# Head norms moved into the next head's turn, the out projection cut in two halves along its contraction, another order in the opening, and latent evictions between modulated chunks

## The diff under test

Four parts. First, the norm of head h-1 is done in head h's turn: its square, its column sums (`stat`, one 512-column matmul, with the samples' sums in `outs`), its reciprocal (`invert`) and its products (`apply`) stand between the events of head h; head 0's turn is taken out of the loop, which now runs heads 1 to 6. Second, the out projection is cut along its contraction: the 32 tiles of heads 0 to 3 (`first_out`) stand between the levels of the last head, and the 32 tiles of heads 4 to 7 (`second_out`) follow, so each chunk of the residual is updated twice. The weights come as four slots of 512 columns by 4 tiles. Third, in the opening x is issued ahead of the conditioning slabs, the constants and the conditioning vector go on ACT's queue, the level masks wait, the transposes of x precede the first conditioning matmuls, and the scaled halves of x precede its squares. Fourth, the latents' evictions stand between the scaled chunks of the next sub-layer's input.

```diff
-    hgrn = [SLOT, 0, 0, SLOT, 0, 0] + [SLOT, 0, SLOT, 0] * 7 + [0] * 2
...
+    hgrn = [SLOT, 0, 0, SLOT, 0, 0] + [SLOT, 0, SLOT, 0] * 8
...
+def hgrn_events(slab, normed=True):
...
+    ada = lambda j: g("ada", slab + j)
+    norm = lambda kind: g(kind) if normed else []
+    comb = g("comb") if slab == ADA_S - 2 else []
+    return (g("vt") + t(0, 3) + g("level", 0) + t(3, 3) + g("level", 1) + t(6, 3) + g("level", 2) + g("finish", 0)
+            + t(9, 3) + g("level", 3) + t(12, 2) + g("outer", 0) + t(14, 2) + ada(0) + g("level", 4) + g("finish", 1)
+            + norm("square") + t(16, 2) + g("level", 5) + t(18, 2) + g("outer", 1) + t(20, 2) + g("level", 6) + t(22, 2)
+            + norm("stat") + g("level", 7) + t(24, 2) + g("outs", normed) + g("kt") + t(26, 2) + g("state")
+            + t(28, 2) + norm("invert") + g("out") + t(30, 2) + ada(1) + comb + g("finish", 3) + norm("apply") + g("end"))
...
 def last_events():
...
+    t = lambda a, n: [("first_out", a, n)]
+    g = lambda kind, j=0: [(kind, j, 0)]
+    return (g("vt") + t(0, 2) + g("level", 0) + t(2, 2) + g("level", 1) + t(4, 2) + g("level", 2) + t(6, 2)
+            + g("level", 3) + t(8, 2) + g("outer", 0) + t(10, 2) + g("level", 4) + g("square", 1) + t(12, 2) + g("level", 5)
+            + t(14, 2) + g("ada", 2) + g("outer", 1) + t(16, 2) + g("level", 6) + t(18, 2) + g("stat") + g("level", 7)
+            + g("outs", True) + t(20, 2) + g("kt") + t(22, 2) + g("state") + g("invert") + g("out") + g("apply")
+            + t(24, 2) + g("end") + g("square", 2) + t(26, 2) + g("stat") + g("stats") + g("invert") + g("apply", 2) + t(28, 4)
+            + g("ada", 3) + g("comb"))
 
...
 
+            sp.dma_start(xs[:], a["x_sample"].rearrange("b s d -> (b s) d")).then_inc(s_xin, 16)
+            for t in range(4):
+                sp.dma_start(xr[:, t, :], a["x_prompt"][0, t * P:(t + 1) * P, :]).then_inc(s_xin, 16)
...
-                    for t in range(4):
-                        sp.dma_start(xr[:, t, :], a["x_prompt"][0, t * P:(t + 1) * P, :]).then_inc(s_xin, 16)
-                    sp.dma_start(xs[:], a["x_sample"].rearrange("b s d -> (b s) d")).then_inc(s_xin, 16)
             ffn(0, 0, ada_v[0], ADA_FIRST * D)
...
+            turns = [(ada_v[0], 8 * D), (kvada_v, 0), (kvada_v, D), (ada_v[1], 0)]
+            for h in range(1, H):
+                for g in range(2):
+                    hgrn_project(h, 2 * g)
+                    view, col = turns[(h - 1) // 2]
+                    ada(view, col, 2 * ((h - 1) % 2) + g)
             for g in range(2):
-                hgrn_project(7, 2 * g)
-                ada(ada_v[1], 0, g)
...
-                columns(hgo_v, m * 256, 256)
+                columns(hgo_v, g * 512, 512, 0, 4)
+                ada(ada_v[1], 0, 2 + g)
+            for g in range(2):
...
-            pool.dma_start(cst[:], a["consts"][:, 0:K_COMB]).then_inc(s_c, 16)
-            pool.dma_start(cr[0:1, :], a["c_prompt"]).then_inc(s_c, 16)
-            pool.dma_start(cr[1:SEQS, :], a["c_sample"]).then_inc(s_c, 16)
...
+            pool.wait_ge(slot_used, ADA_S * ADA_FIRST + 1)
...
+
+            def out_tile(c, k, k0):
+
+                hi, lo = slabs(4, 512)
+                if k == k0:
+                    if c % 4 == 0:
+                        split()
+                    pe.wait_ge(x_upd, T.at("res", c + 1))
+                col = (c % 4) * P
+                mm = tile(c % 2, HIDDEN, hi[:, k - k0, col:col + P], lo[:, k - k0, col:col + P], o_hi[:, k, :], o_lo[:, k, :],
+                          k == k0, k == k0 + 3)
+                if k == k0 + 3:
+                    mm.then_inc(slot_used if c % 4 == 3 else o_part, 1)
+                    if c % 4 == 3:
+                        T.add("slot")
+
+            def second_out():
+
+                for c in range(2):
+                    for k in range(4, 7):
+                        out_tile(c, k, 4)
+                pe.wait_ge(head_hi, H)
+                for c in range(2):
+                    out_tile(c, 7, 4)
+                for c in range(2, KD):
+                    for k in range(4, KD):
+                        out_tile(c, k, 4)
+                T.add("res", KD)
 
...
+                    elif kind == "first_out":
+                        for idx in range(j, j + n):
+                            c, k = divmod(idx, 4)
+                            if idx == 0:
+                                pe.wait_ge(i_read, T.at("proj"))
+                                pe.wait_ge(head_hi, 4)
+                            if idx == 4:
+                                pe.wait_ge(g_read, T.at("proj"))
+                            out_tile(c, k, 0)
+                            if idx == 31:
+                                T.add("res", KD)
...
+                    elif kind == "stat":
+                        pe.wait_ge(head_sq, T.at("ns", 1))
+                        out, done = att()
+                        pe.matmul(out, ones[:], s1[:, 0:NP], start=True, stop=True).then_inc(done, 1)
+                        T.add("ns")
+                    elif kind == "stats":
+                        out, done = att()
+                        pe.matmul(out[:, 0:NS], ones[:], s1[:, NP:NT], start=True, stop=True).then_inc(done, 1)
...
+                        if j:
+                            mm = pe.matmul(out[:, NS:2 * NS], ones[:], s1[:, NP:NT], start=True, stop=True)
                         mm.then_inc(done, 1)
+                    elif kind == "end":
                         T.add("head")
...
             for c in range(KD):
                 mm = pe.transpose(ps[:, 4, c * SEQS:(c + 1) * SEQS], cr[:, c * P:(c + 1) * P], ident[0:SEQS, 0:SEQS])
             mm.then_inc(start_t, 1)
...
+            for c in range(KD):
+                if c >= 4:
+                    pe.wait_ge(x_placed, c - 3)
+                for t in range(4):
+                    mm = pe.transpose(ps[:, c % 4, t * P:(t + 1) * P], xr[:, t, c * P:(c + 1) * P], ident)
+                mm.then_inc(x_t, 1)
             pe.wait_ge(start_c, 1)
+            for c in range(KD):
+                mm = pe.transpose(ps[:, 4, 128 + c * NS:128 + (c + 1) * NS], xs[:, c * P:(c + 1) * P], ident[0:NS, 0:NS])
+            mm.then_inc(x_t, 1)
             for s in range(ADA_S):
                 ada(s)
             pe.wait_ge(s_in, 16 * 10)
...
+            hgrn_step(hgrn_events(0, False), 0, False)
...
             with T.loop(pe, 3, per):
-                for q in range(2):
-                    hgrn_step(hgrn_events(True, 2 * q), q, False)
-            hgrn_step(hgrn_events(True, 0), 0, False)
+                for q in (1, 0):
+                    hgrn_step(hgrn_events(2 * q), q, False)
             hgrn_step(last_events(), 1, False)
-            out_projection(o_hi, o_lo, True)
+            second_out()
...
+
+            def second_out(xh):
+                for c in range(KD):
+                    if c % 4 == 0:
+                        split_hi()
+                        T.add("slot")
+                    x_square(c, updated(c))
+                    scaled(c, xh)
...
+                            T.add("res", KD)
                     elif kind == "ada":
                         ada(j)
+                    elif kind == "square":
+                        act.wait_ge(fk_done, T.at("proj", 0 if j else 1))
+                        if j == 2:
+                            act.wait_ge(head_hi, H - 1)
+                            for b in range(2):
+                                act.wait_ge(att_read[b], T.at(f"att{b}", 1))
+                        act.nop(nofuse=True)
+                        act.activation(s1[:].unsqueeze(1), og[:, bass.ds(h if j == 2 else h - 1, 1), :], ACT.Square
...
+                                       ).then_inc(head_sq, 1)
+                        T.add("ns")
+                    elif kind == "stat":
+                        src, done, count, read = att()
+                        act.wait_ge(done, count)
+                        act.activation(s2[:, 0:NP], src, ACT.Sqrt, scale=1.0 / P, bias=eps[:, 0:1]).then_inc(read, 1)
...
                         act.wait_ge(done, count)
+                        if j:
+                            act.activation(s2[:, NP:NT], src[:, NS:2 * NS], ACT.Sqrt, scale=1.0 / P, bias=eps[:, 0:1]
+                                           ).then_inc(head_root_s, 1)
...
+            act.dma_start(cst[:], a["consts"][:, 0:K_COMB]).then_inc(s_c, 16)
+            act.dma_start(cr[0:1, :], a["c_prompt"]).then_inc(s_c, 16)
+            act.dma_start(cr[1:SEQS, :], a["c_sample"]).then_inc(s_c, 16)
             act.sem_inc(gate_read, 1)
...
             for c in range(KD):
                 scaled(c, hn_hi)
             for s in range(ADA_S):
                 ada(s)
+            for c in range(KD):
+                x_square(c)
             ffn(0, 0, hn_hi)
...
-            for c in range(KD):
+            split_hi()
+            for c in range(4):
                 scaled(c, hnb_hi)
-            split_hi()
```

(196 more changed lines are left out.)

83 lines of the change are left out of this document (15 added, 68 removed).

## What the kernel has to compute

```
def hgrn_layer(h, mix, a, lb, w_in, g_out, w_out):
    q, f, i, g = jnp.split(h @ w_in, 4, axis=-1)
    log_forget = ...; k = (1.0 - lb) * jax.nn.sigmoid(-ff)
    o, S = mix(a, heads(silu(q)), heads(k), heads(i), heads(log_forget))     # 8 heads of 128
    o = rmsnorm(o, g_out.reshape(HG_HEADS, HG_DV))                           # per head and token
    return (o * silu(g)) @ w_out, S

def trunk(...):
    for l in range(2):
        if l == 1:
            ckv, krope = shared_kv(x, ...)       # rmsnorm(x) modulated, @ kv_w_down (256 + 64 columns)
        mods = (silu(c) @ w_ada[l] + b_ada[l])   # shift, scale, gate of three sub-layers
        x = x + 0.5 * gate * swiglu(mod(x, 0), w_ffn_gu[l, 0], w_ffn_down[l, 0])
        x = x + gate * (hgrn_layer if l == 0 else mla_layer)(mod(x, 1))
        x = x + 0.5 * gate * swiglu(mod(x, 2), w_ffn_gu[l, 1], w_ffn_down[l, 1])
    return rmsnorm(x, g_final), ...
```

## Baseline

| what | value |
|---|---|
| time, median of 3 runs | 2585.49 us (2585.37 to 2586.11) |
| profiled execution: its own time, its span | 2586.55 us, 2585.0 us |
| granted TensorE clock, mean | 0.961 of full speed |
| PE busy, PEld busy | 2402.6 us (93%), 2270.4 us (88%) |
| DVE busy, ACT busy | 1232.3 us (48%), 655.0 us (25%) |
| HBM read | 284.83 MB, 113 GB/s over the span |

### One profiled run, no edit

The page is one execution under the profiler, slowest core; times in us unless marked ns, Lnnn a source line. Parts: engine busy times, 40 slices in busy tenths (PEclk is TensorE's granted clock), DMA queues, the critical chain, the costliest instruction groups (busy, mean ns, idle before and its releaser), DMA issues.

```text
span 2585.0 us, 45686 instructions
## 1 busy us (share of the span) xinstructions
PE 2402.6 (93%) x19640; PEld 2270.4 (88%) x19640; DVE 1232.3 (48%) x2232; ACT 655.0 (25%) x810; POOL 53.9 (2%) x78
## 2 busy tenths in 40 slices
PE   5999999899997699999999999999787779999999
PEld 4999999898986599999998999998666459999998
DVE  4443344465657754434455443545554325543443
ACT  3222122222223122211233221123333223221213
POOL 2000000000000000000000000000000100000000
PEclk7999999899999699999999999999898989999999
DMA  7443452434333134434433443312112412323322
GB/s 258 164 163 111 136 164 81 145 116 132 115 132 107 34 114 165 146 100 151 133 98 123 158 150 102 98 62 71 63 38 90 167 78 82 98 70 101 91 73 74
DMA packets 317308, 294.42 MB, mean 114 GB/s; under 512 B 15597, under 2 KB 290116, under 8 KB 316144
## 3 DMA queue, kind: packets, MB, share of 16 engines
q1 hardware_dynamic: 310928, 260.41, 31.2%
q0 software_dynamic: 6240, 31.98, 3.3%
HBM read 284.83 MB, written 7.51 MB: 113 GB/s over the span
## 4 chain that ended last, share of the span: by engine, by line
PE 88%; DVE 6%; ACT 3%; issue 1%; DMA 1%; SPq 0%; DVEq 0%; ACTq 0%
PE ps L689 24%; PE ps L691 24%; PE ps L690 24%; PE ps L720 3%; PE ps L966 2%; PE ps L1252 1%; PE ps L1273 1%; ACT w_hi L1388 1%; DMA xs<-in_x_sample 1%; PE ps L1294 1%; DVE rstd L2107 1%; PE ps L1222 1%; PE ps L1203 1%; PE ps L1002 1%; DVE w_lo L1783 1%
## 5 line engine op out<-in xcount | busy, mean ns | idle before, releaser
L689 PE MATMUL ps<-hn_hi,w_hi 128*128 128x260 f32 (+1 forms) x2608 | 764.3, 293 | 14.1 <-DVE w_lo L1783 5.7
L691 PE MATMUL ps<-hn_hi,w_lo 128*128 128x260 f32 (+1 forms) x2608 | 747.8, 287 | 0.0
L690 PE MATMUL ps<-hn_lo,w_hi 128*128 128x260 f32 (+1 forms) x2608 | 747.6, 287 | 0.0
L1783 DVE TENSOR_TENSOR w_lo<-raw,w_hi 128x2048 fp32r<-128x2048 f32 (+5 forms) x200 | 381.0, 1907 | 345.0 <-ACT w_hi L1388 344.6
L689 PEld LDWEIGHTS ps<-hn_hi,w_hi 128*128 128x128 f32 x2608 | 500.5, 192 | 32.1 <-issue 23.6
L690 PEld LDWEIGHTS ps<-hn_lo,w_hi 128*128 128x128 f32 x2608 | 502.2, 193 | 0.1
L691 PEld LDWEIGHTS ps<-hn_hi,w_lo 128*128 128x128 f32 x2608 | 500.1, 192 | 0.0
L1388 ACT ACTIVATE w_hi<-raw 128x2048 fp32r<-128x2048 f32 (+4 forms) x193 | 319.0, 1654 | 578.4 <-DMA raw<-in_w_ffn_gu 378.0
L689 PE MATMUL ps<-hnb_hi,w_hi 128*128 128x260 f32 (+1 forms) x1456 | 415.5, 285 | 1.3 <-DVE zr L2189 0.9
L691 PE MATMUL ps<-hnb_hi,w_lo 128*128 128x260 f32 (+1 forms) x1456 | 414.8, 285 | 0.0
L690 PE MATMUL ps<-hnb_lo,w_hi 128*128 128x260 f32 (+1 forms) x1456 | 412.6, 283 | 0.0
(11 more groups left out here) (365 smaller groups left out, 2797.7 us busy)
## 6 DMA issues: line engine op xcount, KB each, us to landing
raw<-in_w_ffn_gu SPq DMA_DIRECT2D x176, 512.0 KB
raw<-in_w_ada SPq DMA_DIRECT2D x144, 512.0 KB
raw<-in_w_ffn_down SPq DMA_DIRECT2D x96, 384.0 KB
raw<-in_hg_w_in SPq DMA_DIRECT2D x32, 512.0 KB
raw<-in_w_ffn_down SPq DMA_DIRECT2D x32, 256.0 KB
raw<-in_kv_w_ada SPq DMA_DIRECT2D x16, 512.0 KB
ss<-in_state_hgrn POOLq DMA_DIRECT2D x8, 512.0 KB, 7.3
out<-ss POOLq DMA_DIRECT2D x8, 512.0 KB, 3.4
```

What stands on the lines that cost most here:

```text
L689: pe.matmul(out, wh, xh[:, half], start=start, stop=False)
L690: pe.matmul(out, wh, xl[:, half], start=False, stop=False)
L691: return pe.matmul(out, wl, xh[:, half], start=False, stop=stop)
L1783: ins = dve.tensor_tensor(w_lo[r][:, c], raw[r][:, c], w_hi[:, r, c], ALU.subtract)
```

## Measured

The kernel now needs 1.6% less time.

| | median, us | lowest to highest | ratio to before, 95% interval |
|---|---|---|---|
| before, beside it | 2585.43 | 2583.70 to 2586.11 | |
| changed kernel | 2544.32 | 2541.34 to 2545.78 | 0.9841 (0.9823 to 0.9858) |

The account below looks back on a forecast made before the run. TensorE was taken to bound the kernel nearly everywhere, except DVE in the last head and transfers in the opening. Gains summed as 53 - 15 + 8 + 5 = 51 us, giving 2534 us, within 2516 to 2552.

Parts of the forecast that it names:

- its bound (DVE): Last head: DVE busy 19.55 of 20 us from 840 to 860 us with earlier heads' norms, TensorE only 6.64.
- The step that came out too large: Last head and out projection: 74 us for 127, a gain of 53, from spreading norms and filling with 32 tiles.
- 26 tiles: Out projection after the last head's norm: 26 tiles left at 0.74 us, 19 us, six of each half partly covering the norm.
- The loop's cost: Seven turns of the head loop: 14 to 15 us given back, about 1 us sums and 1 us waits each.
- column sums: Each turn in the loop gains a sum over columns, about 1 us a head.
- new waits: Each looped turn: 1 us added on DVE and ACT, as their norm work comes between the levels.
- the 2.11 us of the old sums: Last head's chain before: read as two heads' column sums, giving about 1 us a head.
- the danger: Looped turns: DVE's long reciprocal holds up every level chain, 10 us in each of seven turns, about 2590 us; slower 0.03.
- The opening: Kernel start, bound by transfers: x first and no squares ahead of the halves bring the first layer 8 us forward.
- the latents: At the latents: their wait of 5.5 us largely goes, a gain of 5 us.

## Looking back

### Why the prediction was right, and where it was short

**Main cause.** The changed kernel is 41 us faster (2585.43 to 2544.32), and the largest term of it is that the norms of the earlier heads no longer stand in the last head's level chain (the levels' matmuls, each waiting for a DVE product). Before, from 840 to 860 us, DVE was busy 19.55 of 20 us there and TensorE 6.64. Last head and out projection, up to the next layer's first conditioning slab, took 141.1 us before and 105.4 after. With the norms moved but the chain left bare of tiles they took 111.9, and the chain itself was through 41 us after its start instead of 70: 29 of these 36 us come from the norms' departure, and only about 6 from the out projection's tiles between the levels. The forecast had put this stretch first, and its bound (DVE) was right. What the norms gave here they partly took elsewhere: the six looped turns became 18.8 us longer, so that the move itself leaves about 10 of the 41 us. No run moves the norms alone, with the out projection still in one piece.

**The step that came out too large: the last head.** The forecast had 74 us from the last head's start to the last residual (43 for the turn, 12 until the last head's norm, 19 for 26 tiles), a gain of 53; the traces have 91.5 for 127.2, a gain of 35.7. The turn took 46.5, with a wait of 5.0 us at its start; 2.6 of it was left when the norm products of head 6 went ahead of the gate's last step. The norm took 15.0. The remaining tiles took 30.0, the largest miss: no tile of the second half ran under the norm as was assumed, since the last four tiles of the first half and a conditioning slab stood there, so that 32 and not 26 were left (23 us at the 0.72 us of six matmuls that start 0.12 us apart). TensorE also waited 3.2 us for an eviction that DVE did behind the split of a weight slot still in transfer, and the clock was 0.89 in the mean after the pauses.

**The loop's cost: too small, and in another place.** The forecast gave 15 us back over seven turns, the last one among them, half of it for column sums and half for new waits; the six looped turns alone cost 18.8 (256.2 to 275.0), with 11.2 us more of busy TensorE and 7.6 more of idling. That is net of a wait for the state (10.7 us) which they had before and lost. (The forecast read the 2.11 us of the old sums as those of two heads; they are one head's at a lowered clock, and the new one takes 0.9 to 1.1 at full clock, so the figure of about 1 us a head stood.) The reciprocal, which was named as the danger, does not hold up every level, as was feared, but it stands at the head of the chain that TensorE waits for once a turn: weight split and reciprocal (2.29 and 3.35 us), gate out of PSUM, table load, sigmoid, gate's last step, norm products, then the product for the first level. In the six turns the gate's last tile was through 2.4 to 2.6 us before DVE, busy with the reciprocal, took it out; no run moves the reciprocal. Moving the products ahead of the gate's last step took the six turns to 266.2 us and the kernel to 2527.22; leaving the roots out, and with them the two table loads a turn, took them to 257.0 and the kernel to 2520.52. Order and table switches are thus most of the cost. What the added work alone costs is not shown: without the switches the turns were 0.8 us longer than before, but without the old wait for the state and at a mean clock of 1.00, where it was 0.98. Each load took 1283 ns in the trace. The Trainium skill, ScalarE: Activation LUTs, What ACT_TABLE_LOAD costs, gives that figure and adds a drain of about 1.38 us to every switch. The trace agrees on the load and shows no such drain on either side: the sigmoid starts right behind its load (672.09 and 1.28 us, then 673.39), and the root's load starts at 655.53, 0.02 us after ACT's work before it.

**What was left out of the sum: head 0's turn.** The forecast had no term for it. It fell from 47.7 to 39.9 us. ACT now splits the weights and copies the conditioning rows before the gate's sigmoid, which is worth 1.4 us (41.2 with that order undone); the wait of 2.1 us for the state is gone with the later weight split (42.2 us with the split back at its old tile); the rest, about 4 us, goes with the clock, 0.89 in that turn before and 1.00 after, and no run isolates it.

**A part that worked against the rest.** The change also moved the split of the next head's first weight slot from tile 26 of a turn to tile 28, and the forecast has no term for that. The move removes the wait for the state, but puts DVE's split of 2.3 us between the state copies and the reciprocal, where it delays the gate: with the split back at its old tile the kernel took 2538.19 us, about 6 us less.

**The opening and the latents: near in size.** 8 us were forecast for the opening, and the first layer's first conditioning slab came 10.1 us earlier (67.7 to 57.6). Its chain of waits now has 20.5 us of transfers (12.9 for the slabs, 7.6 for the first weights) and from 35.75 to 51.43 us work of ACT and DVE, so it is no longer bound by transfers alone. No run separates x first from squares last. For the latents 5 us were forecast; their waits fell from 6.8 us to 2.6, and the whole rest of the kernel is 4.2 us shorter. No run puts their order back.

**Together.** -35.7 for the last head, +18.8 for the loop, -7.8 for head 0, -10.1 for the opening, -1.8 between the opening and head 0, which no run explains, and -4.2 for the rest are the 40.8 us between the two spans. That the total came within 10 us of the forecast is partly luck: the last head gave 17 us too little and the loop cost 4 too much, and 7.8 us at head 0, of which the forecast knew nothing, made up for over a third of that.

### What to carry to other kernels

Work that leaves a stretch where its engine is the bound pays there in full (23 us less work of DVE made the last head's stretch 29 us shorter, with no tiles put in its place between the levels), and what it costs elsewhere is decided by its place in the other engines' order: here 2.6 us of vector products a turn, put behind a gate instead of ahead of it, cost 17 us in the whole kernel, because DVE idled for ACT first and TensorE then waited for both. Before spreading such work over a loop, find in each engine's timeline the gap in which it idles for another engine, and put it there. A function from another table in an otherwise uniform loop costs two loads a turn, and they count when they stand in the chain that TensorE waits for.

### What the runs showed of the hardware

The granted clock fell after stretches in which TensorE was hardly idle. In the changed kernel it is 1.00 from 608 to 612 us, with TensorE busy 3.52 of 4 us, and 0.65 in the next 4 (part of them at 2.4 GHz and part at 1.2); in between lie the samples' sixteen one-column matmuls behind a 0.5 us wait for the root:

```profile
608.00:612.00 4.00, 3.52 (x31) 3.32 (x30) 1.43 (x4) 1.65 (x3) 0.00 (x0) 1.00 0.00 0
612.00:616.00 4.00, 4.00 (x25) 4.00 (x24) 0.00 (x0) 2.70 (x4) 0.00 (x0) 0.65 0.02 4
```

With the roots left out that wait is gone, the same matmuls run, and the clock is 1.00 in all six turns. That this wait alone makes it fall is not shown, since the table loads and part of the wait for qs went with it. Where it falls also varies with nothing changed in these turns: they took 272.6, 275.0, 282.2 and 284.4 us in four kernels that do not differ there, at mean clocks of 0.98, 0.97, 0.94 and 0.93. One kernel's four runs lay up to 9.7 us apart (2538.86 to 2548.58), so a difference of less than about 5 us in the whole kernel can't be told from this by medians of four runs.
